# A decoder-step kernel without its discarded zero products and identity transposes

## The chip, the core and the metric

The kernel runs on one core of one Trainium2 chip. Its five engines are TensorE (PE, with PEld for its weight loads), VectorE (DVE), ScalarE (ACT), GpSimd (POOL) and SyncE (SP, which issues the transfers from memory). The metric is the device time of one execution in microseconds; lower is better.

## The reference, cut to what matters

One step of a decoder with two layers, on 256 prompt tokens behind 16 meta tokens, and on 8 running sequences with 8 new tokens each: 336 rows of 1024 numbers. Layer 0 mixes tokens by causal pooling over windows of 2, 4, 8 and 16, followed by a dense SwiGLU. Layer 1 mixes by latent attention, followed by a SwiGLU in which a router sends each token to two of eight experts.

```
d = concat_g(windowed_mean_g(h) - h)            # pooling, 4 groups of 256 channels
x = x + (d_g @ pool_w_g) * pool_scale
x = x + (silu(h @ w_gate) * (h @ w_up)) @ w_down
x = x + latent_attention(h)
gates = softmax over the top 2 of (h @ w_router + b_router)
x = x + sum_e gates[:, e] * swiglu_e(h)
return rmsnorm(x), ...
```

## The kernel before, in words

The 336 rows are three tiles of 112 tokens. Most products are made from operands that are split into a high and a low part (`three`, lines 1622 to 1624: high by high, high by low, low by high), so that ACT casts each weight tile into its high part (line 742), DVE subtracts to get the low part (line 1092), and TensorE then uses both. Each engine has its own hand-written sequence of instructions and semaphore waits; nothing reorders them but the waits. SP loads weight tiles of 1 MB into a ring of eleven slots, and each load waits until TensorE has used the slot.

In the order of the program, TensorE does the following.

- **Gains.** Four products spread two rows of gains over the partitions (1636), with the results in PSUM banks 0 to 3.
- **Pooling.** Eight products with a tile of zeros, `ZB`, clear all eight banks (1641). The windowed means are then products of the normed tokens with a table of constants: `pool_tile` (1649, 1658), first the high part and then the low part of tile 0, of tile 1 and of tile 2, with the pooling state of the sequences (1670, 1674) last. They accumulate in the same banks. ACT takes each bank's result out as `DTH` (768), DVE makes `DTL` (1116).
- **Pool weights.** 72 products of 256 columns (`three`) apply `pool_w`; DVE adds their results to `X` (1145), the tokens are normed (1080), turned by TensorE (`turn_tile`, 1615) and split by ACT and DVE into `HTH` and `HTL` (757, 1099).
- **Dense SwiGLU** (`dense_step`), eleven chunks of products 336 columns wide; then the attention.
- **Routing.** `route_tile` makes the router's products (2048), a few small products count the tokens of each expert (2065 to 2068, 2081), POOL gathers the tokens of the first item by an indirect transfer (705), TensorE turns them (`turn_tokens`, 2088), ACT and DVE split them into `XH` and `XL` (1002, 1498).
- **Experts.** `unit` runs twelve or fewer groups of three products, 512 columns wide, on each weight tile of 1 MB, item after item.

Between these stand instructions whose results nobody reads. `add_zeros` (1630) adds products of zeros to banks that hold partial sums, or to a bank that is cleared later:

```
add_zeros(0, P, T, 16)      # behind the eight clearing products, before tile 0
add_zeros(0, P, T, 8)       # behind tile 0, and again behind tile 1
for _ in range(10):         # behind the pooling, from the first DTL on
    mm(PS[:, 0, :], ZB[:, 0:P], ZB[:, :], start=True, stop=True)
add_zeros(3 * t, TT, 512, 5)   # ahead of turning tiles 1 and 2 for the dense stage
add_zeros(2, TT, 512, 5)       # behind the last of them
```

`keep_clock` (2076) transposes the identity into bank 6: 18 times before the products of 2081, and 28 times behind them, before the wait for the gather's indices and tokens.

Of the kernel before, what the change touches and what calls it, by code (L numbers as in the profile page):

```python
# [28 lines left out]
P = 128  # L29
# [5 lines left out]
T = SMP + TP  # L35
NT = 3
TT = T // NT
# [165 lines left out]
def program(nc, a, o):  # L203
# [5 lines left out]
    def place(name, shape, dtype, off=None):  # L209
        n = 4 * int(np.prod(shape[1:]))  # L210
        if off is None:
            off = top[0]
            top[0] += (n + 31) // 32 * 32
        return nc.alloc_sbuf_tensor_at(name, shape, dtype, offset=off)
# [17 lines left out]
    ZB = place("ZB", [P, 512], BF16)  # L232
# [161 lines left out]
    PS = ctx.enter_context(nc.psum_tensor("PS", [P, 8, 512], F32))  # L394

    def sem(name):
        return ctx.enter_context(nc.semaphore(name))

    def cn(name, rows=P):
        return (CP if name in dict(_WP) else CN)[0:rows, COL[name][0]:COL[name][1]]  # L400

    ident = cn("ident")
# [20 lines left out]
    pool_mm, pool_act, pool_dve, pool_y, pool_out = (sem(n) for n in ("pool_mm", "pool_act", "pool_dve", "pool_y", "pool_out"))  # L423
# [1180 lines left out]
    def _(pe):  # L1604
        mm = nc.tensor.matmul

        def turn_tile(n, t, before=None):

            before = t if before is None else before
            pe.wait_ge(normed, NT * n + before + 1)  # L1610
            if before:
                pe.wait_ge(turned_act[n], before * (2 if n < 3 else 1))
                pe.wait_ge(turned_dve[n], before * (2 if n < 3 else 1))
            for d in range(KD):
                ins = nc.tensor.transpose(PS[:, d // 4, d % 4 * TT:(d % 4 + 1) * TT], HN[:, t, d * P:(d + 1) * P],
                                          ident[0:TT, 0:TT])
                if d % 4 == 3:
                    ins.then_inc(turned[n], 1)
# [5 lines left out]
            return mm(out, wl, xh, start=False, stop=stop, skip_group_check=True)  # L1624


        def add_zeros(bank, rows, width, count):

            for i in range(count):
                mm(PS[0:rows, bank, 0:width], ZB[:, 0:rows], ZB[:, 0:width], start=False, stop=False, skip_group_check=True)  # L1630

        pe.wait_ge(dve_step, 1)
        pe.wait_ge(rows_in, 32)
        for n in range(4):
            rows = TT if n < 2 else P
# [3 lines left out]
        pe.wait_ge(spread_out, 4)  # L1639
        for d in range(KD):  # L1640
            mm(PS[:, d, 0:T], ZB[:, 0:P], ZB[:, 0:T], start=True, stop=False, skip_group_check=True)
        add_zeros(0, P, T, 16)
        pm = [cn("pm0", TT).rearrange("p (g t) -> p g t", g=4), cn("pm1", TT).rearrange("p (g t) -> p g t", g=4)]
        state = cn("pstate", NB * BUF).rearrange("p (g t) -> p g t", g=4)
        lows = cn("plow", TT).rearrange("p (g t) -> p g t", g=4)

        def pool_tile(t, d, part):
            wide = P if t < NT - 1 else TT
            return mm(PS[:, d, t * TT:t * TT + wide], part[:, t, d * P:(d + 1) * P], pm[min(t, 1)][:, d // 2, 0:wide],
                      start=False, stop=False, skip_group_check=True)  # L1650

        for t in range(NT - 1):
            pe.wait_ge(pool_table, t + 1)
            pe.wait_ge(pool_high, t + 1)
            for d in range(KD):
                pool_tile(t, d, HNH)
                if t == 0:
                    mm(PS[:, d, SMP:SMP + BUF2], HNH[:, 0, d * P:(d + 1) * P], lows[:, d // 2, :], start=False, stop=False,
                       skip_group_check=True)
            pe.wait_ge(pool_low, t + 1)  # L1660
            for d in range(KD):
                pool_tile(t, d, HNL)
            add_zeros(0, P, T, 8)
        pe.wait_ge(pool_high, NT)
        for d in range(KD):
            pool_tile(NT - 1, d, HNH)
# [5 lines left out]
        for d in range(KD):  # L1672
            pool_tile(NT - 1, d, HNL)
            mm(PS[:, d, 0:SMP], STL[:, d * P:(d + 1) * P], state[:, d // 2, :], start=False, stop=True,
               skip_group_check=True).then_inc(pool_mm, 1)
        pe.wait_ge(pool_dve, 1)
        for _ in range(10):
            mm(PS[:, 0, :], ZB[:, 0:P], ZB[:, :], start=True, stop=True)
        for n, (t, half) in enumerate(POOL_ORDER):
            if n == 0:  # L1680
                pe.wait_ge(pool_dve, 5)
# [13 lines left out]
        for t in (1, 2):  # L1695
            for i in range(3):
                mm(PS[0:TT, 3 * t - 1 + i, :], ZB[:, 0:TT], ZB[:, 0:512], start=True, stop=False, skip_group_check=True)
            add_zeros(3 * t, TT, 512, 5)
            turn_tile(1, t)
        add_zeros(2, TT, 512, 5)  # L1700
        pe.wait_ge(turned_dve[1], 2 * NT)

        def dense_step(c, q, last=False):
# [91 lines left out]
        for p in range(H // 2):  # L1795
# [4 lines left out]
            for c in range(2):  # L1800
                ins = mm(PS[:, key_bank(p), 0:TP], WUK[:, c, 2 * p * NOPE:(2 * p + 2) * NOPE], CKT[:, c, SMP:T],  # L1801
                         start=(c == 0), stop=(c == 1))
# [227 lines left out]
        for h in range(H):  # L2030
            lo = h % 2 * VH
            for c in range(2):
                ins = mm(PS[lo:lo + VH, h // 8, (h // 2 % 4) * SMP:(h // 2 % 4 + 1) * SMP],
                         WUV[:, c, h * VH:(h + 1) * VH], OLT[:, c, h, :], start=(c == 0), stop=(c == 1),
                         skip_group_check=True)
# [27 lines left out]
        for t in range(NT):  # L2063
            for s in range(t + 1):
                mm(PS[0:TT, 3, t * NE:(t + 1) * NE], ONEH[:, 0:TT] if s < t else UPH[:, :], BOTH[:, s, :],
                   start=(s == 0), stop=(s == t))
# [3 lines left out]

        def keep_clock(count):

            for _ in range(count):
                nc.tensor.transpose(PS[:, 6, 0:P], ident, ident)

        keep_clock(18)
        pe.wait_ge(diag_made, 2)
        for n in range(2 * NT):  # L2080
            ins = mm(PS[:, 7, 0:MAXI + 1], OB[:, n, :], MV[:, n, :], start=(n == 0), stop=(n == 2 * NT - 1))
# [33 lines left out]
        def units(j, order, lo, hi):  # L2115
            for i in range(lo, hi):
                unit(order[i], NU * (j + 1) + NF + i, (NF + i) % RING, (NF + i) % HIGH)

        keep_clock(28)
        pe.wait_ge(i_idx, 1)  # L2120
        turn_tokens(0)
        pe.wait_ge(i_xl, 2)
# [3 lines left out]
        for v in range(2):  # L2126
            for n in range(2 * NT):
                ins = mm(PS[:, 5, 0:MAXI + 1], OB[:, n, :], MG[:, v, n, :], start=(v == 0 and n == 0), stop=(v == 1 and n == 2 * NT - 1),
                         skip_group_check=True)
# [126 lines left out]
```

## Time and profile before

| | |
|---|---|
| median of 3 runs | 1410.09 us (1409.81 to 1410.17) |
| the profiled execution, its own time | 1408.18 us |
| its span | 1406.5 us |
| mean granted TensorE clock | 0.978 of full speed |
| PE busy | 1359.8 us, 97% of the span |
| DVE / ACT busy | 957.9 us (68%) / 795.1 us (57%) |

The busy time of PE is a sum over instructions that overlap in the engine's pipeline, so 97% does not mean that the engine works at its peak for 97% of the time. The granted clock is a share of 2.4 GHz: 1.00 is that level, 0.50 is 1.2 GHz, and a number between them is a stretch that has some of both. The page shows both levels: the mean of 0.978 leaves some 60 us at the lower one. What an engine waits for is told in brackets behind its instruction, with the idle time in us and the releaser.

### The profile page before, as it was taken

The page shows a single profiled execution, that of the slowest core. Times are in us where ns is not written, and L with a number is a line of the kernel's source. Part 1 is how long each engine was busy: PE and PEld are TensorE (multiplying, and loading weights), DVE is VectorE, ACT ScalarE, POOL GpSimd, SP SyncE. Part 2 cuts the span into 40 slices and gives each one's busy share as a digit, 9 for nine tenths or more (in the row PEclk, how much of TensorE's full clock was granted, in tenths as well). Part 3 has the DMA queues.
Part 4 walks back from the last instruction along what each step waited for, and adds up shares of the span by engine and source line. Part 5 has one row for each costly group of instructions (what it writes and reads, how often), then busy time and mean ns, then how long its engine had stood idle before and what let it go on. Part 6 is the DMA issues. An engine that isn't in the chain of part 4 may idle for free.

```text
span 1406.5 us, 19586 instructions
## 1 busy us (share of the span) xinstructions
PE 1359.8 (97%) x7023; PEld 1123.7 (80%) x7023; DVE 957.9 (68%) x918; ACT 795.1 (57%) x789; POOL 95.3 (7%) x128
## 2 busy tenths in 40 slices
PE   8999999989999999979999999999999999999995
PEld 6898989878777766557888888888888888888884
DVE  5634334355346454346988888889888888898886
ACT  4433333334535333225777777777777777777773
POOL 2000000002200000120001001001010010010100
PEclk9999999999979999989999999999999999999998
DMA  9534343230210422386999999999999999999991
GB/s 296 192 132 148 120 149 119 81 135 15 60 44 1 156 74 59 124 327 258 377 363 366 405 374 369 396 367 389 380 367 406 372 369 395 367 389 380 368 340 38
DMA packets 137160, 354.06 MB, mean 252 GB/s; under 512 B 18396, under 2 KB 54828, under 8 KB 137109
## 3 DMA queue, kind: packets, MB, share of 16 engines
q1 hardware_dynamic: 133501, 341.40, 65.8%
q0 software_dynamic: 3616, 12.09, 2.9%
q8 instruction: 28, 0.46, 0.1%
q14 instruction: 15, 0.12, 0.0%
HBM read 344.41 MB, written 9.20 MB: 251 GB/s over the span
## 4 chain that ended last, share of the span: by engine, by line
PE 87%; SPq 4%; DVE 3%; issue 3%; ACT 2%; DMA 1%; POOL 0%; DVEq 0%; ACTq 0%; POOLq 0%
PE PS L1622 24%; PE PS L1624 24%; PE PS L1623 24%; PE PS L1958 2%; PE PS L2095 1%; SPq L565 1%; SPq L563 1%; SPq L567 1%; PE PS L2025 1%; PE PS L1932 1%; PE PS L1828 1%; PE PS L1864 1%; PE PS L1630 1%; PE PS L1801 1%; PE PS L1636 1%
## 5 line engine op out<-in xcount | busy, mean ns | idle before, releaser
L1092 DVE TENSOR_TENSOR LOW<-RAW,UH 128x2048 fp32r<-128x2048 f32 x275 | 628.2, 2292 | 145.7 <-ACT UH L742 145.5
L742 ACT CAST UH<-RAW 128x2048 fp32r<-128x2048 f32 x275 | 526.2, 1914 | 250.3 <-PE PS L1624 250.3
L1622 PE MATMUL PS<-UH,XH 128*128 128x512 f32 (+1 forms) x768 | 289.0, 376 | 1.6 <-DVE XL L1498 1.6
L1623 PE MATMUL PS<-LOW,XH 128*128 128x512 f32 (+1 forms) x768 | 287.2, 374 | 0.0
L1624 PE MATMUL PS<-UH,XL 128*128 128x512 f32 (+1 forms) x768 | 286.6, 373 | 0.0
L1622 PEld LDWEIGHTS PS<-UH,XH 128*128 128x128 f32 x768 | 145.3, 189 | 27.4 <-DVE XL L1498 1.8
L1624 PEld LDWEIGHTS PS<-UH,XL 128*128 128x128 f32 x768 | 144.9, 189 | 25.9
L1623 PEld LDWEIGHTS PS<-LOW,XH 128*128 128x128 f32 x768 | 145.2, 189 | 24.6
L1622 PE MATMUL PS<-UH,ATH 128*128 128x512 f32 x352 | 138.1, 392 | 1.9 <-DVE ATL L1514 1.9
L1624 PE MATMUL PS<-UH,ATL 128*128 128x512 f32 x352 | 137.3, 390 | 0.0
L1623 PE MATMUL PS<-LOW,ATH 128*128 128x512 f32 x352 | 137.1, 390 | 0.0
L1622 PE MATMUL PS<-HTH,UH 128*128 128x336 f32 x352 | 111.4, 316 | 0.6 <-DVE HTL L1099 0.6
L1624 PE MATMUL PS<-HTH,LOWPAIR 128*128 128x336 f32 x352 | 111.6, 317 | 0.0
L1623 PE MATMUL PS<-HTL,UH 128*128 128x336 f32 x352 | 110.9, 315 | 0.0
L1622 PEld LDWEIGHTS PS<-UH,ATH 128*128 128x128 f32 x352 | 66.1, 188 | 15.7 <-issue 2.4
L1624 PEld LDWEIGHTS PS<-UH,ATL 128*128 128x128 f32 x352 | 66.1, 188 | 13.9
L1623 PEld LDWEIGHTS PS<-LOW,ATH 128*128 128x128 f32 x352 | 66.2, 188 | 13.4
L1092 DVE TENSOR_TENSOR LOWPAIR<-PAIR,UH 128x2048 fp32r<-128x2048 f32 x22 | 50.4, 2293 | 27.2 <-ACT UH L742 27.1
L1622 PEld LDWEIGHTS PS<-HTH,UH 128*128 128x128 f32 x352 | 66.1, 188 | 1.5 <-issue 1.0
L1623 PEld LDWEIGHTS PS<-HTL,UH 128*128 128x128 f32 x352 | 66.4, 189 | 0.4
L1624 PEld LDWEIGHTS PS<-HTH,LOWPAIR 128*128 128x128 f32 x352 | 66.3, 188 | 0.0
L812 ACT CAST AH<-AF 128x336 fp32r<-128x336 f32 x22 | 10.4, 473 | 82.0 <-DVE AF L1183 82.0
(326 smaller groups left out, 1709.9 us busy)
## 6 DMA issues: line engine op xcount, KB each, us to landing
RAW<-in_moe_w_down SPq DMA_DIRECT2D x88, 1024.0 KB, 5.0
RAW<-in_moe_w_gate SPq DMA_DIRECT2D x64, 1024.0 KB, 5.4
RAW<-in_moe_w_up SPq DMA_DIRECT2D x64, 1024.0 KB, 5.1
RAW<-in_moe_w_gate SPq DMA_DIRECT2D x24, 768.0 KB, 7.5
RAW<-in_moe_w_up SPq DMA_DIRECT2D x24, 768.0 KB, 8.0
PAIR<-in_ffn_w_gate SPq DMA_DIRECT2D x11, 1024.0 KB, 5.3
PAIR<-in_ffn_w_up SPq DMA_DIRECT2D x11, 1024.0 KB, 7.8
RAW<-in_ffn_w_down SPq DMA_DIRECT2D x11, 1024.0 KB, 5.0
```

Source lines behind the costliest of these rows:

```text
L563: page = sp.value_load(PAGES[0:1, b * NPG:(b + 1) * NPG][:, bass.ds(i, 1)], min_val=0, max_val=nphys - 1)
L565: sp.dma_start(CC[b % 3][:, to, 0:KL], a["cache_ckv"][0, one, :, :].rearrange("e p c -> p e c"))\
L567: sp.dma_start(CC[b % 3][:, to, KL:KL + ROPE], a["cache_kpe"][0, one, :, :].rearrange("e p c -> p e c"))\
L742: nc.scalar.copy(dst, src).then_inc(unit_high, 1)
L1092: V_.tensor_tensor(dst, src, high.bitcast(F32), ALU.subtract).then_inc(unit_low, 1)
L1622: mm(out, wh, xh, start=start, stop=False, skip_group_check=True)
L1623: mm(out, wh, xl, start=False, stop=False, skip_group_check=True)
L1624: return mm(out, wl, xh, start=False, stop=stop, skip_group_check=True)
L1630: mm(PS[0:rows, bank, 0:width], ZB[:, 0:rows], ZB[:, 0:width], start=False, stop=False, skip_group_check=True)
L1636: mm(PS[0:rows, n, :], ONES[:, 0:rows], ROWS[:, n // 2, n % 2 * 512:n % 2 * 512 + 512], start=True, stop=True)\
L1801: ins = mm(PS[:, key_bank(p), 0:TP], WUK[:, c, 2 * p * NOPE:(2 * p + 2) * NOPE], CKT[:, c, SMP:T], start=(c == 0), stop=(c == 1))
L1958: ins = mm(PS[0:TT, mix_bank(i), :], OT[:, k, t * TT:(t + 1) * TT], WO[:, k, half * 512:(half + 1) * 512], start=(k == 0), stop=(k == KD - 1))
```

## The change

It takes out `add_zeros` and its five calls (16, twice 8, twice 5 and 5 products), the loop of ten zero products with the wait in front of it, and `keep_clock` with its two calls. The products that clear banks (1641, and 1697 in front of `turn_tile`) stay, as all else does; no instruction is added or moved, and on the other engines nothing changes.

```diff
-        def add_zeros(bank, rows, width, count):
-
-            for i in range(count):
-                mm(PS[0:rows, bank, 0:width], ZB[:, 0:rows], ZB[:, 0:width], start=False, stop=False, skip_group_check=True)
-
...
             mm(PS[:, d, 0:T], ZB[:, 0:P], ZB[:, 0:T], start=True, stop=False, skip_group_check=True)
-        add_zeros(0, P, T, 16)
...
                 pool_tile(t, d, HNL)
-            add_zeros(0, P, T, 8)
...
-        pe.wait_ge(pool_dve, 1)
-        for _ in range(10):
-            mm(PS[:, 0, :], ZB[:, 0:P], ZB[:, :], start=True, stop=True)
...
                 mm(PS[0:TT, 3 * t - 1 + i, :], ZB[:, 0:TT], ZB[:, 0:512], start=True, stop=False, skip_group_check=True)
-            add_zeros(3 * t, TT, 512, 5)
             turn_tile(1, t)
-        add_zeros(2, TT, 512, 5)
...
-        def keep_clock(count):
-
-            for _ in range(count):
-                nc.tensor.transpose(PS[:, 6, 0:P], ident, ident)
-
-        keep_clock(18)
         pe.wait_ge(diag_made, 2)
...
-        keep_clock(28)
         pe.wait_ge(i_idx, 1)
         turn_tokens(0)
```

## Rows read from the trace of the kernel before

**Rows 1.** The page, part 4: shares of the chain that ended last, by engine.
```profile
PE 87%; SPq 4%; DVE 3%; issue 3%; ACT 2%; DMA 1%; POOL 0%; DVEq 0%; ACTq 0%; POOLq 0%
```
**Rows 2.** Waits, 640 to 1400 us: who waited for whom, us in total, times, longest.
```profile
ACT UH L742 <- PE PS L1624: 191.1, 235, 8.2
```
**Rows 3.** The chain that ended last, 0 to 70 us, summed by line.
```profile
by line: PE PS L1630 10.7%; PE PS L1622 10.4%; PE PS L1636 10.2%; PE PS L1623 9.9%; PE PS L1624 9.7%; PE PS L1649 6.9%; DVE X L1145 4.2%; ACT DTH L768 4.1%; issue 3.7%; PE PS L1641 3.4%; DVE HTL L1099 3.2%; DVE HN L1080 2.9%; ACT PWH L773 2
```
**Rows 4.** Timeline of PE, 0 to 80 us: start, us, line, operation, count, [idle before].
```profile
10.68 2.40 PE L1641 MATMUL PS<-ZB 128*128 128x336 bf16 x8 [0.88 <-DVE PSC L1106]
12.88 4.30 PE L1630 MATMUL PS<-ZB 128*128 128x336 bf16 x16
...
25.40 0.30 PE L1649 MATMUL PS<-CP,HNL 112*128 112x112 f32 x1
...
25.62 0.30 PE L1649 MATMUL PS<-CP,HNL 112*128 112x112 f32 x1
...
27.05 0.44 PE L1649 MATMUL PS<-CP,HNL 112*128 112x112 f32 x1
...
27.48 3.73 PE L1678 MATMUL PS<-ZB 128*128 128x512 bf16 x10
30.85 0.47 PE L1622 MATMUL PS<-PWH,DTH 128*112 128x256 f32 x1
...
39.46 0.28 PE L1624 MATMUL PS<-PWH,DTL 128*112 128x256 f32 x1
...
49.23 0.42 PE L1622 MATMUL PS<-HTH,UH 128*128 128x336 f32 x1 [0.55 <-DVE HTL L1099]
...
49.80 0.32 PE L1622 MATMUL PS<-HTH,UH 128*128 128x336 f32 x1
...
50.26 0.31 PE L1622 MATMUL PS<-HTH,UH 128*128 128x336 f32 x1
```
**Rows 5.** Timeline of ACT, 0 to 52 us.
```profile
21.25 1.05 ACT L763 CAST HNH<-HN 112x1024 fp32r<-112x1024 f32 x1 [2.54 <-DVE HN L1080]
...
25.83 1.47 ACT L768 CAST DTH<-PS 128x336 fp32r<-128x336 f32 x4 [2.59 <-PE PS L1674]
```
**Rows 6.** Timeline of DVE, 0 to 52 us.
```profile
23.47 1.22 DVE L1128 TENSOR_TENSOR STL<-ST,STH 120x1024 fp32r<-120x1024 f32 x1
...
28.26 1.22 DVE L1122 TENSOR_TENSOR PWL<-PW,PWH 128x1024 fp32r<-128x1024 f32 x1 [0.21 <-ACT PWH L773]
...
32.38 2.29 DVE L1092 TENSOR_TENSOR LOWPAIR<-PAIR,UH 128x2048 fp32r<-128x2048 f32 x1
...
40.23 1.40 DVE L1145 TENSOR_TENSOR X<-X,PS 112x512 f32<-112x512 f32 x2
```
**Rows 7.** Windows: length, busy us (count) of PE, PEld, DVE, ACT, POOL, PEclk, DMA, GB/s.
```profile
24.00:27.40 3.40, 3.40 (x31) 3.40 (x30) 2.92 (x5) 1.57 (x5) 1.41 (x1) 0.93 1.03 385
27.40:31.00 3.60, 3.60 (x13) 1.51 (x12) 3.39 (x7) 3.60 (x7) 2.89 (x4) 0.60 1.10 349
```
**Rows 8.** Timeline of PE, 598 to 650 us: routing and the first expert tiles.
```profile
620.90 3.77 PE L2076 MATMUL PS<-CN 128*128 128x128 f32 x18
625.27 0.83 PE L2081 MATMUL PS<-MV,OB 112*128 112x14 f32 x6 [0.59 <-DVE MV L1489]
...
631.11 1.06 PE L2088 MATMUL PS<-CN,XN 128*128 128x128 f32 x8 [1.87 <-DMA XN<-tokens_normed,IDX]
633.74 0.50 PE L1622 MATMUL PS<-UH,XH 128*128 128x512 f32 x1 [1.56 <-DVE XL L1498]
```
**Rows 9.** Window of the 18 identity transposes, columns as in Rows 7.
```profile
620.90:625.00 4.10, 3.78 (x22) 3.54 (x21) 3.50 (x15) 0.00 (x0) 0.00 (x0) 0.59 0.93 339
```
**Rows 10.** The chain in order of time, 595 to 680 us: after a gap within the first item.
```profile
659.51 1.97 PE PS L2095 x8
661.48 0.43 PE PS L1622
...
665.32 0.23 PE PS L1622
```

## The prediction

> **What bounds the kernel now.** I read the chain of waits first. TensorE makes 87% of it [rows 1], so most of what is added on that engine adds to the end. For the expert stage, over half of the span, I then read the waits: ACT's casts wait for TensorE, 191.1 us in 235 waits, and the list has no wait of TensorE for a transfer [rows 2]. The dense stage likewise starts when TensorE gets its last operand and then runs without a gap [rows 4]. So a delay before either stage, or slower products at its start, is carried to the end undiminished. That leaves two stretches to read closely: the first 50 us, and the routing from 615 to 640 us.
>
> Next comes the question which of the removed instructions are on the path. The chain of the first 70 us puts 10.7% on line 1630 [rows 3], about 7.5 us of zero products. Read alone, that promises a gain. But the same rows carry a second message, the clock. At 10.68 the eight clearing products, 336 columns each, take 2.20 us up to the next line's start [rows 4], 0.275 us each: 336 columns at the lower level, 1.2 GHz. In the dense stage three products of the same width take 0.46 us, from 49.80 to 50.26 [rows 4], 0.153 each: the upper level, 2.4 GHz. What lies between the two states are the zero products. (For these first microseconds I go by durations.) Later the granted clock can be read. From 24.0 to 27.4 the mean is 0.93, because the clock falls near 26.9 although TensorE was busy throughout, with narrow pooling products [rows 7]. A pair of them then takes 0.43 us, from 27.05 to 27.48, against 0.22 from 25.40 to 25.62 [rows 4]. The ten zero products run next, and within them the clock rises again: a mean of 0.60 over 3.6 us is 2.9 us at the lower level [rows 7].
>
> **The change, part by part.** All is reckoned against the profiled execution, 1408.18 us (a span of 1406.5 and 1.7 around it). The median shown is 1.9 us above it, and I add the sum to the median.
>
> *Pooling (32 zero products gone: 16, 8 and 8).* Without the first 16, the narrow products can start at 12.88 instead of about 17, yet at the lower level, and nothing in them would raise it: the same products let it fall at 26.9. They are 16 pairs at 0.43 and 40 single ones, for which I take half a pair, 0.21: 6.9 + 8.4 = 15.3 us. Tile 2's high part is not there before 22.30 (21.25 + 1.05) [rows 5], and what precedes it (8 pairs, 24 singles, 8.5 us) ends at 21.4, so 0.9 us are spent waiting: the end is 12.88 + 15.3 + 0.9 = 29.1, against 27.48 before. ACT takes out the banks from 25.83, 0.37 apart [rows 5]; now they come from about 26.2, 0.43 apart, so its four copies end at 27.9 instead of 27.2. That 0.7 us passes through ACT's queue to the first dense weight tile, which DVE handles from 32.38 on, ahead of all its additions to `X` [rows 6]. The path is 0.7 us later.
>
> *Pool weights (the ten zero products gone).* 72 products run from 30.85 to 39.46, 0.12 each [rows 4]. They need the low part of the first half of the weights, which was there at 29.48 (28.26 + 1.22) [rows 6], 2.2 us after ACT's fourth copy [rows 5]; the ten zeros held them back until 30.85. Now that part comes at 27.9 + 2.2 = 30.1, so they start 0.7 us sooner, but at the lower level: 256/336 of 0.275 is 0.21 each. How long that lasts is unknown; the rows bound it. In the zero products of 27.48 the rise took 2.9 us [rows 7]; in the experts, wide products start at 661.48 at 0.43 each and go to 0.23 at 665.32, 3.84 us later [rows 10]; from 10.68 on it took nearly all 24 zero products, some 6 us [rows 4]. I take 3.84, as the nearest case, with 2.9 and 6 as ends. The stage loses 3.84 x (1 - 0.12/0.21) = 1.6 us and starts 0.7 sooner, so it ends 0.9 late. DVE adds its last two results only at 40.23, after a norm [rows 6], so that 0.9 is mostly the same delay as the 0.7 before it. Both together: +0.7, between -0.7 (no loss of clock, see the second rival) and +1.4 (6 us).
>
> *Turning the tiles, and the first dense products (15 zero products gone).* TensorE now has, from 41 to 50 us, only 24 short transposes, six clearing products and waits. I think that the clock falls there, since it fell at 26.9 with less waiting. One tile's turn at the lower level costs about 0.6 on the way through ACT and DVE (half of the 0.9 by which eight transposes grow, 1.06 to 1.97 [rows 8, 10], and a little for the queues); whether it falls before that turn is open, so I put 0.4. The dense stage then starts slow: 3.84 x (1 - 0.153/0.275) = 1.7. Together +2.1, between 0 (the clock holds) and 4.0 (6 us slow, and two tiles).
>
> *Routing (46 identity transposes gone).* None of them is on the path: the 18 are over before the operand that TensorE waits for comes at 625.27, and the 28 end 1.87 us before the gathered tokens [rows 8]. So nothing is saved. What they do is in the window from 620.9 to 625.0: the clock is at half when they start, and the mean of 0.59 has it rise within them [rows 9]. Without them only six products of 14 columns and eight transposes stand between the router and the experts. The six, on the path, cost 0.1 more each, 0.6, as narrow singles did. The eight transposes grow from 1.06 [rows 8] to 1.97 [rows 10], of which ACT's first cast covers some: +0.6. The experts' first products then start like those at 661.48: nine at 0.43 instead of 0.23 [rows 10], +1.8, between 1.4 and 2.9 for 2.9 and 6 us. Together +3.0.
>
> There is a rule against this. The row shows the clock rise in a stretch in which TensorE did hardly anything but transposes [rows 9]. The Trainium skill, TensorE: Matmul & The Clock Gate, Part 4 on transposes, states that the full clock doesn't engage for transpose mode, which doesn't count as busy in the same way. By that rule the 46 transposes do nothing, and the sum would be 3.0 us smaller. The trace disagrees: here they did raise it.
>
> **Sum:** 0.7 + 2.1 + 3.0 = +5.8 us, 1414.0 against the profiled execution and 1415.9 against the median.
>
> **The rivals.**
> - *The clock holds in the dense stage.* The six clearing products and 24 transposes may be enough from 41 to 50 us. For it: between the 28 transposes and the experts there are 4.5 us with eight transposes alone, and the products at 633.74 were at once quick [rows 8]. Then 0.7 + 3.0 = +3.7, 1413.8.
> - *The zeros lead.* If the clock at both stages doesn't depend on them, removing them only takes work off the path. The pooling's last products would then start when the state's low part is there, 24.69 [rows 6], not at 25.40 [rows 4]: -0.7 us in all, 1409.4, not slower. It decides as soon as the first narrow products run at 0.22 a pair. Against it: 0.275 us a product up to 12.88, and the fall at 26.9 under the same products. The whole 7.5 us that the chain names could go only if the tokens came earlier, which they don't [rows 5]; that would be 1402.6.
> - *Transposes don't raise the clock.* Something else raised it between 620.9 and 625.0, and the routing term is nothing: +2.8 or, with a dense stage at full clock, +0.7; 1412.9 or 1410.8.
> - *Slow rises.* Each restart takes 6 us: 1.4 + 4.0 + 1.2 + 2.9 = +9.5, 1419.6.
>
> **How the numbers follow.** The forecast has 0.55, the first rival 0.22, the zeros leading 0.06 and the whole of the chain's share 0.03, transposes that don't count 0.06, slow rises 0.08. The range, 1412.3 to 1418.6, holds the forecast with its bounds, the first rival and part of the last two. A measurement can tell 0.2%, 2.8 us, from no change. Slower by more than that are the forecast, slow rises and the first rival but for its low end, and a part of the transposes' case: 0.84. Within it: 0.13. Faster: 0.03.
>
> **What would show it.** Pairs of lines 1649 and 1658 at 0.43 from 13 us on; the pool weights' first products at 0.21; dense products near 0.28 for some 4 us; a granted clock of 0.50 from the router's products until past the experts' first products, and these at 0.43. From then on each line's mean as before, and the same gaps. It is wrong if the dense stage starts before 49.2, or if the experts' first products take 0.23.

## The result, and the profile after

| | before | changed |
|---|---|---|
| median of 10 runs each, taken together | 1408.73 us (1404.67 to 1410.57) | 1413.53 us (1409.33 to 1418.13) |
| ratio, 95% interval | | 1.0045 (1.0032 to 1.0059) |
| profiled execution, its time and span | 1408.18, 1406.5 us | 1413.61, 1412.0 us |
| PE busy | 1359.8 us | 1353.4 us |
| mean granted clock | 0.978 | 0.975 |

The change takes 6.4 us of busy time off TensorE, and the program becomes 0.45% slower: 6.3 us by the ratio (4.5 to 8.3 by its interval), 4.8 us by the two medians. The runs also tell something that the three runs shown at first did not: either kernel's times spread over 6 to 9 us. One reading needs care. The window of 30 to 36 us of the changed kernel's trace shows a granted clock of 1.00, although its products take 0.21 us each there (below), against 0.12 in [rows 4]. So the front is read by durations, and the means of the clock in the table miss such stretches.

The front of the program in the timeline of PE of the changed kernel (line numbers behind the edits are lower by 5 to 19; 1643, 1652 and 1667 are the pooling's 1649, 1658 and 1674):

```profile
12.95 0.45 PE L1643 MATMUL PS<-CP,HNH 112*128 112x128 f32 x1
13.20 0.32 PE L1652 MATMUL PS<-CP,HNH 112*128 112x16 f32 x1
13.37 0.45 PE L1643 MATMUL PS<-CP,HNH 112*128 112x128 f32 x1
...
22.35 1.96 PE L1643 MATMUL PS<-CP,HNH 112*128 112x112 f32 x8 [0.64 <-ACT HNH L763]
...
29.02 0.38 PE L1667 MATMUL PS<-CP,STL 120*128 120x64 f32 x1
30.42 0.55 PE L1622 MATMUL PS<-PWH,DTH 128*112 128x256 f32 x1 [1.03 <-DVE PWL L1122]
30.77 0.41 PE L1623 MATMUL PS<-PWL,DTH 128*112 128x256 f32 x1
30.98 0.41 PE L1624 MATMUL PS<-PWH,DTL 128*112 128x256 f32 x1
...
42.02 0.96 PE L1615 MATMUL PS<-CN,HN 112*128 112x112 f32 x8 [0.26 <-DVE HN L1080]
...
48.20 1.73 PE L1615 MATMUL PS<-CN,HN 112*128 112x112 f32 x8 [0.34 <-DVE HTL L1099]
51.41 0.41 PE L1622 MATMUL PS<-HTH,UH 128*128 128x336 f32 x1 [1.48 <-DVE HTL L1099]
51.66 0.31 PE L1623 MATMUL PS<-HTL,UH 128*128 128x336 f32 x1
51.81 0.32 PE L1624 MATMUL PS<-HTH,LOWPAIR 128*128 128x336 f32 x1
```

The narrow products start 4 us sooner than in [rows 4], but a pair takes 0.42 (12.95 to 13.37), and the last product of the pooling starts at 29.02, not sooner but later: before, the products behind it had started at 27.48. The pool weights' products start at 30.42 and take 0.21 each (30.77 to 30.98). The third tile's turn takes 1.73 where the first takes 0.96, and the dense stage starts at 51.41 instead of 49.23. Its products are at 0.153 from the second one on (51.66 to 51.81).

The routing of the changed kernel, the same view (2063 is the six products, 2070 the tokens' transposes):

```profile
627.54 1.45 PE L2063 MATMUL PS<-MV,OB 112*128 112x14 f32 x6 [4.22 <-DVE MV L1489]
634.00 1.94 PE L2070 MATMUL PS<-CN,XN 128*128 128x128 f32 x8 [5.01 <-DMA XN<-tokens_normed,IDX]
637.34 0.79 PE L1622 MATMUL PS<-UH,XH 128*128 128x512 f32 x1 [1.40 <-DVE XL L1498]
637.93 0.63 PE L1623 MATMUL PS<-LOW,XH 128*128 128x512 f32 x1
638.36 0.63 PE L1624 MATMUL PS<-UH,XL 128*128 128x512 f32 x1
...
640.41 0.40 PE L1623 MATMUL PS<-LOW,XH 128*128 128x512 f32 x1
```

Windows of the changed kernel (columns as in [rows 7]):

```profile
622.00:634.00 12.00, 2.25 (x16) 2.10 (x16) 8.92 (x31) 1.69 (x3) 4.22 (x3) 0.50 0.73 257
634.00:640.00 6.00, 4.60 (x14) 3.68 (x15) 4.69 (x4) 1.17 (x2) 2.33 (x3) 0.50 0.19 59
```

The clock stays at half from 622 to 640. Beside [rows 8], the six products take 1.45 instead of 0.83, the transposes 1.94 instead of 1.06, and the experts' first six products 0.43 (637.93 to 638.36) instead of 0.23. The delay against the trace of before is 2.2 us at the dense start, 2.3 at the six products, 2.9 at the tokens, 3.6 at the experts' first product and 5.0 at the fourth weight tile's cast (641.81 against 636.85). From there on it only shifts where the clock falls in a gap: in the first item, the changed kernel's clock rises sooner behind the hidden values (1.2 us given back), in the last item it falls for 3.4 us, as it doesn't in the trace of before (1.6 us more). So 5.0 of the 5.5 us of this pair of traces come from the two stretches, and the rest is a balance of later gaps. It is one pair: the sections below show how much either trace depends on its draw.

### The profile page after: what moved, and what is told of

It reads as the page before. It is cut to its first block, busy times and chain, and to the rows that moved or that the text cites. A ratio compares the mean times of both kernels' runs of the same rounds, so it can differ in the third digit from the quotient of the medians.

```text
span 1412.0 us, 19380 instructions
## 1 busy us (share of the span) xinstructions
PE 1353.4 (96%) x6920; PEld 1122.0 (79%) x6920; DVE 957.8 (68%) x918; ACT 795.8 (56%) x789; POOL 95.0 (7%) x128
## 4 chain that ended last, share of the span: by engine, by line
PE 86%; SPq 4%; DVE 3%; issue 3%; ACT 2%; DMA 1%; POOL 0%; DVEq 0%; ACTq 0%; POOLq 0%
PE PS L1622 25%; PE PS L1624 24%; PE PS L1623 24%; PE PS L1946 2%; PE PS L2077 1%; SPq L565 1%; SPq L567 1%; SPq L563 1%; PE PS L2013 1%; PE PS L1920 1%; DVE HN L1080 1%; PE PS L2070 1%; ACT SCR L750 1%; PE PS L1816 1%; PE PS L1852 1%
```

## The experiments

Ratios are to runs of the kernel before on the same chip (29 to 35 runs); in us, the ratio's difference from 1 times 1409. In the diffs, `...` marks lines left out.

### The front alone, and the routing alone

e1_front_out takes out the zero products and keeps the transposes:

```diff
-        add_zeros(0, P, T, 16)
...
-            add_zeros(0, P, T, 8)
...
-        pe.wait_ge(pool_dve, 1)
-        for _ in range(10):
-            mm(PS[:, 0, :], ZB[:, 0:P], ZB[:, :], start=True, stop=True)
...
-            add_zeros(3 * t, TT, 512, 5)
...
-        add_zeros(2, TT, 512, 5)
```

> Takes out the zero products alone (16, 8, 8, 10 and 15) and keeps the 46 identity transposes. Clock theory: the front part of the change alone. The first dense product starts at 51.4 us as in the changed kernel (49.23 before, +2.2), and the experts' first products keep 0.23 us each; some 2.2 us over the kernel before, and no more than that from the routing. Rival, the zeros lead: the dense stage starts at or before 49.2 and the time is the same or lower. Rival, everything comes from the routing: dense start unchanged, time unchanged.

Measured: 1.0017 (1.0004 to 1.0031), +2.4 us. The dense stage starts at 51.01, near the 51.4 expected. The experts' first products were expected to keep 0.23; in this trace seven of them take 0.43, although all the transposes are there. And the front differs from the changed kernel's, with the same code. PE's timeline of e1_front_out, and a window of it:

```profile
48.42 0.96 PE L1615 MATMUL PS<-CN,HN 112*128 112x112 f32 x8 [0.99 <-DVE HTL L1099]
51.01 0.64 PE L1622 MATMUL PS<-HTH,UH 128*128 128x336 f32 x1 [1.63 <-DVE HTL L1099]
51.46 0.48 PE L1623 MATMUL PS<-HTL,UH 128*128 128x336 f32 x1
51.74 0.48 PE L1624 MATMUL PS<-HTH,LOWPAIR 128*128 128x336 f32 x1
...
637.98 0.63 PE L1622 MATMUL PS<-UH,XH 128*128 128x512 f32 x1
638.41 0.63 PE L1623 MATMUL PS<-LOW,XH 128*128 128x512 f32 x1
...
640.84 0.40 PE L1623 MATMUL PS<-LOW,XH 128*128 128x512 f32 x1
```

```profile
51.00:57.00 6.00, 5.99 (x21) 5.99 (x22) 4.49 (x2) 3.88 (x3) 0.00 (x0) 0.50 0.03 8
57.00:60.00 3.00, 3.00 (x21) 3.00 (x21) 0.00 (x0) 0.45 (x1) 0.00 (x0) 1.00 0.00 0
```

Here the third tile's turn is quick, and the dense products take 0.28 each (51.46 to 51.74) for 6 us. In the changed kernel's trace the clock fell sooner, as the third tile's turn shows (1.73 against 0.96 us), and was back when the dense stage began. Its 48th dense product is 2.2 us later than before (58.71 against 56.54), that of e1_front_out 4.5 (61.05).

e2_turns_out takes out the transposes and keeps the zero products:

```diff
-        keep_clock(18)
...
-        keep_clock(28)
```

> Takes out the 46 identity transposes alone and keeps every zero product. Clock theory: the routing part of the change alone. Dense start at 49.2 as before; the six products of line 2081 grow from 0.83 to 1.45 us, the eight transposes of the tokens from 1.06 to 1.94, and the experts' first six to nine products take 0.43 instead of 0.23: +2.7 us up to the fourth weight tile, and between +1 and +4 at the end, as the later clock changes fall. Rival, transposes don't raise the clock (so something else does between 620.9 and 625.0): the granted clock rises there all the same, and the time is that of before.

Measured: 1.0025 (1.0017 to 1.0034), +3.5 us. PE's timeline and the windows of e2_turns_out:

```profile
626.44 1.45 PE L2080 MATMUL PS<-MV,OB 112*128 112x14 f32 x6 [4.22 <-DVE MV L1489]
632.97 1.94 PE L2087 MATMUL PS<-CN,XN 128*128 128x128 f32 x8 [5.08 <-DMA XN<-tokens_normed,IDX]
636.32 0.79 PE L1622 MATMUL PS<-UH,XH 128*128 128x512 f32 x1 [1.40 <-DVE XL L1498]
...
641.17 0.63 PE L1624 MATMUL PS<-UH,XL 128*128 128x512 f32 x1
```

```profile
618.00:626.00 8.00, 1.26 (x12) 1.08 (x11) 5.72 (x27) 2.10 (x2) 0.00 (x0) 0.50 1.00 383
636.00:642.00 6.00, 5.68 (x13) 4.45 (x14) 2.46 (x2) 0.11 (x1) 0.99 (x1) 0.50 0.27 87
```

The clock doesn't rise near 624: it is at half for the whole of 618 to 626, where the kernel before has it rise [rows 9]. So the transposes did raise it, and the rival that something else did falls. The rule of the Trainium skill (TensorE: Matmul & The Clock Gate, Part 4: PE-mode transpose), that the full clock doesn't engage for transposes, is not what these runs show: 0.50 from 618 to 626 without the transposes, and a rise within them to a mean of 0.59 in [rows 9]. These are fp32 transposes, and no run tried another type. The slow expert products last some 6 us here. By the ratios the two halves add up, 2.4 + 3.5 = 5.9 against 6.3 for both; each half is known to 1 or 2 us only.

### Which transposes

```diff
 e3_only_18_out                e4_only_28_out
-        keep_clock(18)        -        keep_clock(28)
```

> Takes out the first 18 identity transposes alone; the 28 behind line 2081 stay. Clock theory: the clock is still at half when line 2081 runs (+0.6 us), the 28 then start at 0.21 each and raise the clock within 3 to 6 us, so they end near the arrival of the gathered tokens; tokens and experts at full clock or nearly: +0.6 us, up to +1.6 where the 28 end late and hold up the tokens. If the two sets are one and the same for the clock, the 18 are all but free to go. Rival, transposes don't count: clock up near 624 as before, time as before.

> Takes out the last 28 identity transposes alone; the 18 ahead of line 2081 stay. Clock theory: the clock rises within the 18 as before, line 2081 at 0.83 us, but from 626.1 to 631.1 TensorE then does nothing, the clock falls before the experts start, and their first six to nine products take 0.43: +1.3 to +2.5 us. If one rise is enough to hold the clock over the 5 us of the gather, 0. Rival, transposes don't count: time as before.

Measured: e3_only_18_out 0.9994 (0.9984 to 1.0004), no difference; e4_only_28_out 1.0015 (1.0005 to 1.0024), +2.1 us. PE's timeline of e3_only_18_out, then of e4_only_28_out:

```profile
624.21 1.45 PE L2080 MATMUL PS<-MV,OB 112*128 112x14 f32 x6 [4.22 <-DVE MV L1489]
625.51 5.34 PE L2076 MATMUL PS<-CN 128*128 128x128 f32 x28
630.79 1.06 PE L2087 MATMUL PS<-CN,XN 128*128 128x128 f32 x8
633.42 0.50 PE L1622 MATMUL PS<-UH,XH 128*128 128x512 f32 x1 [1.56 <-DVE XL L1498]
```

```profile
624.49 0.83 PE L2081 MATMUL PS<-MV,OB 112*128 112x14 f32 x6 [0.65 <-DVE MV L1489]
630.40 1.94 PE L2088 MATMUL PS<-CN,XN 128*128 128x128 f32 x8 [5.08 <-DMA XN<-tokens_normed,IDX]
633.75 0.79 PE L1622 MATMUL PS<-UH,XH 128*128 128x512 f32 x1 [1.40 <-DVE XL L1498]
```

Without the 18, the six products cost their 0.6, and the 28 start slow, raise the clock themselves and end just as the tokens come. Without the 28, the 18 do raise it, and it is lost again in the 5 us of the gather. The last 28 carry the stage; with them in place, the 18 save at most the 0.6.

The traces of all the kernels that keep the 28 tell more, ten of them with the kernel before. In six (e3_only_18_out, f1_pool_out, g1_more, h1_lean_item, h2_item, h3_lean) the 28 end within 0.5 us of the tokens, and the experts' first products are quick in all six. In the other four they end 1.9 us ahead, because the clock was up when they began and they take 3.3 us instead of 4.7 to 5.3. Of these, only the trace of before has quick products; in e1_front_out, f2_ten_out and f3_fifteen_out six or seven of them take 0.43. So the kernel before loses the clock here too in some executions; how often, the runs without a trace don't tell. In the three traces without the 28 (the changed kernel, e2_turns_out, e4_only_28_out) the products are slow every time.

### Which zero products

```diff
 f1_pool_out: the 16 and the two 8
-        add_zeros(0, P, T, 16)
...
-            add_zeros(0, P, T, 8)
 f2_ten_out
-        pe.wait_ge(pool_dve, 1)
-        for _ in range(10):
-            mm(PS[:, 0, :], ZB[:, 0:P], ZB[:, :], start=True, stop=True)
 f3_fifteen_out
-            add_zeros(3 * t, TT, 512, 5)
...
-        add_zeros(2, TT, 512, 5)
```

> Takes out the 32 zero products of the pooling alone (16, 8 and 8); the ten and the fifteen stay. Clock theory: the narrow pooling products run at the lower level, pairs at 0.43 us, ACT's first copy comes near 26.4 instead of 25.83, and the ten then run at the lower level and raise the clock as before but 1 to 1.6 us later; dense start +0.6 to +2 us. If these zeros only take time: the first copy comes at 25.1 or so, dense start up to 0.7 us earlier.

> Takes out the ten zero products ahead of the pool weights alone; the pooling's 32 and the fifteen stay. Clock theory: the clock falls near 26.9 as before, the first pool-weight products start near 29.6 instead of 30.85 but at 0.21 us each; the loss from the clock (1.6 us where it lasts 3.8) is all but paid by the start 1.2 us earlier: dense start between -0.2 and +0.8 us. If these zeros only take time: -0.7 to -1.2.

> Takes out the fifteen zero products between the tiles' turns and the dense stage alone. Clock theory as it stood in the prediction: the clock falls on the way and the first dense products take 0.28 us for some 4 us: dense start 0 to +0.6, and +1.7 more behind it. Rival, seen in the changed kernel's trace: a fall may come so early that the rise falls together with the dense start; then only a tile's turn is slower, +0.6 or less, and the dense products are at 0.153. If these zeros matter for nothing: 0.

Measured: f1_pool_out 1.0014 (1.0005 to 1.0024), +2.0 us; f2_ten_out 1.0009 (0.9997 to 1.0020), not told from zero by its interval; f3_fifteen_out 0.9995 (0.9984 to 1.0006), none. PE's timeline of f1_pool_out, and a row of f2_ten_out's with its window:

```profile
29.14 3.90 PE L1676 MATMUL PS<-ZB 128*128 128x512 bf16 x10
32.70 0.47 PE L1622 MATMUL PS<-PWH,DTH 128*112 128x256 f32 x1
```

```profile
29.44 0.55 PE L1622 MATMUL PS<-PWH,DTH 128*112 128x256 f32 x1 [2.77 <-DVE PWL L1122]
```

```profile
28.40:35.20 6.80, 5.76 (x27) 5.76 (x28) 6.76 (x9) 3.25 (x4) 1.82 (x3) 0.50 1.09 373
```

Without the pooling's zeros, the ten bear the slow clock and hold the pool weights back to 32.70. Without the ten, these products start as soon as their operand is there and bear it themselves, for 5.8 us. The fifteen, on which the prediction laid the largest single share of the front, show no use that the times can tell, with the other zeros in place: their interval ends at +0.8 us. A run that keeps only the fifteen was not made.

The clock does fall there without them, though not each time. In four of the five traces without the fifteen it is at half for 3 to 7 us between 40 and 57 us (the changed kernel, e1_front_out, h1_lean_item, h3_lean, but not f3_fifteen_out); in two of the eight with them (e2_turns_out, h2_item). In h3_lean it falls within the first dense products, as forecast, for 3 us. PE's timeline of h3_lean:

```profile
50.16 0.48 PE L1622 MATMUL PS<-HTH,UH 128*128 128x336 f32 x1
50.44 0.48 PE L1623 MATMUL PS<-HTL,UH 128*128 128x336 f32 x1
```

That made its 48th dense product 1.3 us later than before (57.84), while the fall in the two traces with the fifteen made it 0.9 later. Whether the fifteen change the odds is not shown by so few traces.

### More of the same, and less

g1_more adds fillers in other waits, h2_item only the one in the first item, h3_lean takes out the 18 and the fifteen, h1_lean_item does both:

```diff
 g1_more
             turn_tile(3, t, i)
+            keep_clock((0, 14, 6)[i])
...
+        keep_clock(24)
         pe.wait_ge(diag_made, 1)
...
+                add_zeros(2, TT, 512, 10)
                 pe.wait_ge(act_low, 2 * q + 2)
 g1_more (and the same line as in h2_item), h2_item, h1_lean_item
         ins.then_inc(r_cnt_mm, 1)
+        keep_clock(20)
         pe.wait_ge(items_known, 2)
 h3_lean, h1_lean_item
-        keep_clock(18)
...
-            add_zeros(3 * t, TT, 512, 5)
...
-        add_zeros(2, TT, 512, 5)
```

> The kernel before with more of the same, where its trace shows the clock fall in a wait of TensorE: 14 and 6 identity transposes in the second and third tile's routing, 24 ahead of the counts, 20 before the first item's hidden values are turned, and ten zero products added to a bank that holds partial sums ahead of the last dense products. Clock theory: the third tile's router products at 1.74 instead of 3.12 us (-1.4), the turned hidden values at 1.06 instead of 1.97 and nine expert products at 0.23 instead of 0.43 (-2.6), the last dense products at full clock (-1.3): 4 to 5 us under the kernel before. If TensorE's own queue makes the added work count: 0 or slower.

> The kernel before with the 20 identity transposes ahead of the first item's turned hidden values as its only change. From the turn of the hidden values to the sixth weight cast behind it 17.5 us instead of 19 to 20: -1.5 us up to there. Theory that the gain is kept: 1.5 us under the kernel before. Rival: the experts' later gaps (the last item) pay it back: 0.

> The kernel before without the 18 transposes and without the fifteen zero products, nothing added. If the two savings of their own runs add, -1 to -1.6 us; if they were only the spread of the executions, 0.

> The kernel before without the 18 transposes and without the fifteen zero products, and with 20 identity transposes ahead of the first item's turned hidden values. If the parts add: -0.9 (the 18) and -0.7 or less (the fifteen), and in the first item -1.5 us (line 2095 at 1.09 instead of 1.97, no expert product at 0.43): 2 to 3 us under the kernel before. If the fifteen or the 18 were a reserve for executions in which the clock falls at another moment, the median stays above that, at -1 or so.

Measured: g1_more 0.9985 (0.9970 to 1.0000), h2_item 0.9991 (0.9977 to 1.0005), h3_lean 0.9989 (0.9976 to 1.0002), h1_lean_item 1.0003 (0.9989 to 1.0018). None is clearly faster than the kernel before: every interval reaches 1. The small gains of h2_item and h3_lean can't be told from none, and h1_lean_item, which has both, shows none. PE's timeline of g1_more, in the routing and in the first item (2045 is the filler, 2055 the third tile's router products, 2084 the six products, 2098 the hidden values):

```profile
612.54 1.04 PE L2045 MATMUL PS<-CN 128*128 128x128 f32 x6
613.51 3.12 PE L2055 MATMUL PS<-WR,HT 128*112 128x8 f32 x16
616.49 4.43 PE L2045 MATMUL PS<-CN 128*128 128x128 f32 x24
...
625.49 0.83 PE L2084 MATMUL PS<-MV,OB 112*128 112x14 f32 x6 [2.21 <-DVE MV L1489]
...
659.71 1.09 PE L2098 MATMUL PS<-CN,EA 128*128 128x128 f32 x8
```

In the first item the filler works: 1.09 instead of 1.97 [rows 10], and from there to the sixth weight cast 17.5 us instead of 20.1. But the 20.1 is a draw as well: the eight transposes take 1.09 or 1.10 in all three traces with the filler, and also in three of the ten without it (e2_turns_out, e3_only_18_out, h3_lean). In the routing the fillers don't work: the third tile's products still take 3.12, the expected 1.4 us is not there, and the 24 hold up the path behind them: the six products start 12.0 us after those router products, where the kernel before needs 11.1 (614.15 to 625.27).

## Why the prediction was right

Direction and size came out: +5.8 forecast, +6.3 by the ratio (4.8 by the medians), with 2.8 and 3.0 for the two stretches and 2.4 and 3.5 measured for each alone. The time came out lower than forecast, 1413.53 against 1415.9: the three runs that I started from, with a median of 1410.09, lie near the top of the ten of before, whose median is 1408.73. Within the front the sum owes something to luck: in the changed kernel's trace the first term was too small by 0.9 and the second too large by 1.5, and the two errors partly cancel (2.2 together against 2.8). Step by step:

- **Pooling and pool weights**, +0.7. The steps came as worked out: pairs at 0.42, 0.21 for the wide ones, the wait for tile 2, the last narrow product at 29.02 and so the end near 29.2 (29.1 forecast). The size was off. I took 3.84 us for the clock to rise; in the changed kernel it took about 5.8, as in f2_ten_out. The first norm behind it came 1.6 us late (40.59 against 39.02), a little over the upper end of 1.4.
- **Turning the tiles and the dense products**, +2.1. As put there, the two halves of this term were to come together; the traces show one or the other: a slow turn and quick dense products (changed kernel), or a quick turn and slow dense products (e1_front_out). From the norm to the dense start the changed kernel lost 0.6, and nothing more behind it; e1_front_out lost 2.7 on the dense products alone. That the fifteen zero products are what holds the clock there is not shown: without them alone no loss was measured, and the loss that was measured comes with the 32 and perhaps the ten.
- **Routing**, +3.0. Six products +0.6 (measured 0.62), tokens to experts +0.6 (0.7), the experts' first products +1.8 (1.4 in the changed kernel, about 2.5 in e2_turns_out). The premise that the kernel before starts them quick held in its own trace, not in three others with the transposes in place.
- **Rivals.** That the zeros lead is excluded by e1_front_out: quicker starts, later end. That transposes don't raise the clock is excluded by e2_turns_out and by the rise within the 18 in e4_only_28_out. Slow rises turned out to be a part of the spread, not another case: in the changed kernel, wide products took 5.8 us to the rise at the pool weights and 2.9 at the experts.

What I took too lightly is that a trace is one draw. In the trace of before the ten zeros ran slow, 3.73 us [rows 4]. In e3_only_18_out, whose front is the same code, they ran quick:

```profile
26.72 2.33 PE L1678 MATMUL PS<-ZB 128*128 128x512 bf16 x10
29.67 0.37 PE L1622 MATMUL PS<-PWH,DTH 128*112 128x256 f32 x1 [0.62 <-DVE PWL L1122]
```

so "before" itself isn't one number at this place: the pool weights start at 30.85 or 29.67. The fall at 26.9, too, stands in the trace of before alone: in the nine others with the pooling's zeros the last pairs still take 0.22. What carries the pooling's term is the other side, the pairs at 0.42 to 0.43 from the first to the last in all three traces without these zeros (the changed kernel, e1_front_out, f1_pool_out).

## What to carry to other kernels

An instruction whose result nobody reads may still be work: before removing it, look at what the products behind it cost with and without it, and at the granted clock around it. In these runs fillers paid where the engine otherwise waited and wide products followed, and those that ran past the arrival of the operand held it up. Of 103 such instructions, 15 zeros and 18 transposes could go without a loss that can be measured, together as well (h3_lean), and the last 28 alone carry some 2 us. At the experts the products were quick in all six traces in which the filler ended just as the operand came, and in one of the four in which it ended 1.9 us ahead. When a time depends on when a clock rises, one trace is one draw: judge by runs, and take the spread of rise times as the bound (2.9 to 6.2 us of slow wide products at the pool weights and at the start of the experts here).

## What was unexpected of the hardware

- The same code finds the clock rising at different moments in different executions: the dense stage's first products took 0.28 us for 6 us in one trace and 0.153 from the second one on in another.
- The clock fell at 613 us in g1_more although TensorE was busy nearly without a gap before. A window of g1_more, and the one behind it:

```profile
610.00:613.00 3.00, 2.86 (x29) 2.77 (x30) 1.54 (x2) 0.64 (x2) 1.38 (x3) 1.00 1.03 412
613.00:617.00 4.00, 4.00 (x23) 3.70 (x22) 0.92 (x5) 4.00 (x3) 0.10 (x1) 0.50 1.02 383
```

It was busy with sixteen router products of 8 columns, eight transposes and the six of the filler. As at 26.9 us in the trace of before, being busy with narrow products did not hold the clock; why the filler among them didn't suffice was not settled.
